# Moving triangular and compressed masks from TensorE to GpSimd, with panel loads between them, weighted filling and half-panel gates at the start

**Profiler page.** The page is one execution under the profiler, slowest core; times in us unless marked ns, Lnnn a source line. Parts: engine busy times, 40 slices in busy tenths (PEclk is TensorE's granted clock), DMA queues, the critical chain, the costliest instruction groups (busy, mean ns, idle before and its releaser), DMA issues.

```text
span 1992.1 us, 32467 instructions; the slowest of 8 cores (1983.7 to 1992.1 us)
## 1 busy us (share of the span) xinstructions
PE 1927.6 (97%) x12186; PEld 1090.1 (55%) x12186; DVE 553.5 (28%) x1484; ACT 571.8 (29%) x971; POOL 201.9 (10%) x235
## 2 busy tenths in 40 slices
PE   4899999999999999999999999999999999999998
PEld 2444465575566567666444555555444444444687
DVE  4420014224324323534111333322211111111225
ACT  3321216545555555554212000111100011111013
POOL 0101101001000100001111111111111111111200
PEclk9899999999999999999999999999999999999999
DMA  9926523213211411134766565656565565655974
GB/s 215 226 43 81 65 29 44 22 22 37 29 23 23 43 22 23 23 43 65 90 80 80 69 85 65 85 70 80 64 84 73 76 84 65 84 76 73 247 102 160
DMA packets 242104, 147.90 MB, mean 74 GB/s; under 512 B 39456, under 2 KB 236448, under 8 KB 238752
## 3 DMA queue, kind: packets, MB, share of 16 engines
q0 software_dynamic: 235760, 110.50, 44.7%
q1 hardware_dynamic: 6192, 35.31, 5.2%
HBM read 247.89 MB, written 8.39 MB: 129 GB/s over the span
## 4 chain that ended last, share of the span: by engine, by line
PE 91%; DMA 3%; DVE 2%; ACT 2%; issue 1%; DVEq 0%; POOL 0%; ACTq 0%; SPq 0%; POOLq 0%
PE psum L366 91%; DMA sb_pan<-w_in 1%; DMA sb_KV<-w_in 1%; DMA sb_R<-xctx 1%; DMA sb_KV<-xctx 1%; ACT sb_pT L706 0%; PE psum L377 0%; DVE sb_oc L883 0%; ACT sb_oc L685 0%; ACT sb_R L615 0%; DVE sb_R L791 0%; DVE sb_obf L936 0%; DVE sb_oc L936 0%; ACT sb_pT L703 0%; DVE sb_sm L874 0%
## 5 line engine op out<-in xcount | busy, mean ns | idle before, releaser
L366 PE MATMUL psum<-sb_hT,sb_pan 128*128 128x512 bf16 (+2 forms) x4096 | 880.5, 364 | 7.6 <-DVE sb_hT L800 5.2
L366 PEld LDWEIGHTS psum<-sb_hT,sb_pan 128*128 128x128 bf16 x4096 | 398.1, 98 | 415.5 <-issue 16.8
L366 PE MATMUL psum<-sb_hT,sb_KV 128*128 128x512 bf16 (+2 forms) x2048 | 409.5, 361 | 0.0
L366 PE MATMUL psum<-sb_R,sb_KV 128*128 128x512 bf16 (+1 forms) x1328 | 318.5, 348 | 3.1 <-ACT sb_oc L685 1.2
L366 PEld LDWEIGHTS psum<-sb_hT,sb_KV 128*128 128x128 bf16 x2048 | 200.4, 98 | 202.7 <-issue 2.5
L706 ACT ACTIVATE sb_pT<-psum 128x512 bf16<-128x512 f32 x392 | 233.5, 597 | 253.4 <-PE psum L366 251.8
L626 ACT ACTIVATE sb_KV<-psum,sb_cA 128x512 f32<-128x512 f32 (+2 forms) x144 | 92.5, 642 | 689.6 <-PE psum L366 689.6
L1059 POOL DMA_DIRECT2D sb_pan<-w_in x116 | 101.9, 887 | 1013.7 <-PE psum L366 992.3
L366 PEld LDWEIGHTS psum<-sb_R,sb_KV 128*128 128x128 bf16 x1328 | 129.8, 98 | 73.0 <-issue 5.6
L366 PE MATMUL psum<-sb_KV,sb_pT 128*128 128x129 bf16 x1728 | 168.8, 220 | 0.3 <-ACT sb_pT L706 0.3
L366 PEld LDWEIGHTS psum<-sb_KV,sb_pT 128*128 128x128 bf16 x1728 | 131.3, 98 | 65.2 <-issue 1.5
(11 more groups left out here) (106 smaller groups left out, 1088.1 us busy)
## 6 DMA issues: line engine op xcount, KB each, us to landing
sb_pan<-w_in POOLq DMA_DIRECT2D x82, 512.0 KB, 7.3
sb_KV<-w_in POOLq DMA_DIRECT2D x54, 512.0 KB, 7.4
sb_R<-xctx SPq DMA_DIRECT2D x8, 1024.0 KB, 10.1
sb_KV<-xctx SPq DMA_DIRECT2D x8, 1024.0 KB, 15.0
sb_pan<-w_in POOLq DMA_DIRECT2D x32, 256.0 KB, 5.8
sb_pan<-p_conv POOLq DMA_DIRECT2D x16, 512.0 KB, 7.1
sb_KV<-p_attn POOLq DMA_DIRECT2D x16, 512.0 KB, 6.7
sb_hT<-xctx SPq DMA_DIRECT2D x8, 1024.0 KB, 13.2
```

The costliest lines, as they stand in the source:

```text
L366: return pe.matmul(out, lhsT=lhsT, rhs=rhs, start=start, stop=stop, skip_group_check=True)
```

**Starting point.**

| what | value |
|---|---|
| time, median of 3 runs | 1992.01 us (1992.0 to 1994.23) |
| profiled execution: its time, span of its slowest core | 1993.64 us, 1992.1 us |
| TensorE busy | 1927.6 us (97%) |
| VectorE, ScalarE, GpSimd busy | 553.5, 571.8, 201.9 us |
| TensorE busy in 0 to 25, 25 to 50, 50 to 75, 75 to 100, 100 to 150 us | 5.60, 14.93, 22.31, 20.82, 50.00 us |
| DMA busy share in those stretches | 0.94, 0.89, 0.99, 1.05, 0.23 |
| granted TensorE clock in those stretches | 1.00, 0.89, 0.84, 0.86, 1.00 |
| TensorE busy in the six stretches of 100 us from 300 to 900 us | 97.99, 97.36, 99.95, 97.29, 98.70, 97.85 us |
| TensorE waits for VectorE `sb_selb` L907 (selection), 290 to 960 us | 4.8 us in 6 waits |
| GpSimd's issue of one panel transfer into `sb_pan` | 887 ns, 116 times |

**Task.**

```python
hn = rmsnorm(x, norm_g); proj = hn @ w_in + b_in          # 2048 x 2048 @ 2048 x 19504
kcb, vcb = compress_blocks(kc, ...), compress_blocks(vc, ...)   # 127 blocks of 32, stride 16
o_cmp, p_cmp = compressed_attention(q, kcb, vcb)           # mask: block end <= t
idx = select_blocks(p_cmp, S)                              # top 8 of 32 blocks of 64 keys
o_sel = selected_attention(q, ks, vs, idx)                 # mask: key <= t
o_win = window_attention(q, kw, vw)                        # mask: t - 512 < key <= t
o_attn = gb0 * o_cmp + gb1 * o_sel + gb2 * o_win
y_attn = (o_attn * silu(z_attn)) @ p_attn
y_conv = (short_conv(u, c_b, c_c) * silu(z_conv)) @ p_conv
out = final_rmsnorm(x + (gm0 * y_attn + gm1 * y_conv) @ w_o)
```

**Modification.** Three matmul masks and their tables go. GpSimd zeroes the masked exponentials in place by position, and issues the panel loads between these operations in one program order. The fill is spread with weights (2.0 for the first two query tiles of a group, 1.5 for the third, 1.0 after), not evenly. The first four panels get a semaphore for their first half; the gates between x tiles and panels use it, and the transposes of x tiles 8 to 15 and their statistics come later in their engines' orders. A Square on a dummy value runs first on ScalarE, and the value additions of tiles 8 to 15 on VectorE come after a few of its waits.

```diff
-X_BEHIND = (4, 8, 10, 12)
+X_BEHIND = {4: 0, 8: 3}
+FIRST_PANELS = 4
 def fill_plan(...)
+    unit = upto[-1] / sum(chunks[i].n for i in fill)
...
+        weight = [2.0, 2.0, 1.5, 1.0, 1.0, 1.0, 1.0, 1.0]
+        plans = [fill_plan(chunks, fills[g], [weight[u % 8] for u, j in items[group0[g]:group0[g + 1] - 6]])
+        def edge(it):
+            u, j = items[it]
+            ql = 2 * (u % 8) + 1
+            br, kt = unit_items(u)[j]
+            return "lo" if kt == ql else "hi" if br == 2 and kt == ql - 4 else None
...
             def panel_ready(i):
+                    if k < FIRST_PANELS:
+                        pe.wait_ge(d_half[k], 16)
-            later = {1: (4, 5, 6, 7), 3: (8,), 5: (9,), 7: (10,), 9: (11,), 11: (12,), 12: (13,), 13: (14,), 15: (15,)}
+            later = {1: (4, 5, 6, 7), 9: (8,), 10: (9,), 11: (10,), 12: (11,), 13: (12,), 14: (13,), 15: (14,), 17: (15,)}
...
             def cmp_scores(u):
-                mm(ps, kcbT[:, g, :], qT[...], True, False)
-                mm(ps, cB[0:127, CB_ID:CB_ID + 127], cmpb[...].to_broadcast([127, 4, 128]), False, True).then_inc(s_sc, 1)
+                mm(ps, kcbT[:, g, :], qT[...], True, True).then_inc(s_sc, 1)
             def cmp_values(u, k, heads):
-                pe.wait_ge(s_sa, sa_at["cs", u])
+                pe.wait_ge(s_cut, cut_at["cs", u])
             def score(it):
-                if edge is not None:
-                    t = mm(ps, ident, edge.unsqueeze(1).to_broadcast([128, 4, 128]), False, True)
             def values(it):
-                pe.wait_ge(s_sa, sa_at["item", it])
+                if edge(it):
+                    pe.wait_ge(s_cut, cut_at["item", it])
+                else:
+                    pe.wait_ge(s_sa, sa_at["item", it])
...
 def pool_program(pool):
+            def load(k):
-                    pool.wait_ge(s_xn, (4, 8, 10)[k - 1])
+                if k == 0:
+                    pool.wait_ge(d_x[0], 16)
+                elif k == 1:
+                    pool.wait_ge(d_x[2], 32)
+                elif k <= 3:
+                    pool.wait_ge(d_half[k - 1], 16)
+            def cut(it):
+                pool.wait_ge(s_sa, sa_at["item", it])
+                pool.affine_select(out=p, in_=p, pattern=[[0, 4], [1 if lo else -1, 128]], compare_op=ALU.is_ge,
+                                   fill=0.0, base=0 if lo else -1, channel_multiplier=-1 if lo else 1).then_inc(s_cut, 1)
+            def cmp_cut(u):
+                pool.wait_ge(s_sa, sa_at["cs", u])
+                pool.affine_select(out=p, in_=p, pattern=[[0, 4], [1, 128]], compare_op=ALU.is_ge, fill=0.0,
+                                   base=128 * (2 * qt + 1) - 31, channel_multiplier=-16).then_inc(s_cut, 1)
...
+            for it, (u, j) in enumerate(items):
+                if it + 2 < len(items) and edge(it + 2):
+                    cut(it + 2)
+                if cmp_at(u, j):
+                    cmp_cut(u + 1)
+                for i in filled(u, j):
+                    upto = i + 1
+                while k < len(panels) and after[k] is not None and after[k] < upto:
+                    load(k)
+                    k += 1
 def sp_program(sp):
-                    sp.wait_ge(d_pan[X_BEHIND.index(tt)], 32)
+                    sp.wait_ge(d_half[X_BEHIND[tt]], 16)
```

More of the change, by code:

```diff
@@ L42 @@
 CB_ID = 0
[L43 to L47, removed]
+CB_E = 128
+CB_AGG = CB_E + 2048
 CB_N = CB_AGG + 32
@@ L156, in plan_panels, with fill_plan @@
         before = [j for j in range(k) if panels[j].slot == p.slot]
-        loads.append(sum(2 * len(panels[j].src) for j in before + [k]))
+        loads.append(sum((2 if j >= FIRST_PANELS else 1) * len(panels[j].src) for j in before + [k]))
         after.append(last[before[-1]] if before else index.get(p.after))
     return panels, chunks, index, first, loads, after, fills
[L162 to L170, removed]
+def fill_plan(chunks, fill, weights):
+    plan = [[] for _ in weights]
+    upto = list(itertools.accumulate(weights))
+    unit = upto[-1] / sum(chunks[i].n for i in fill)
+    at, s = 0, 0
+    for i in fill:
+        lo = 0
+        for kc in range(16):
+            while s + 1 < len(plan) and (at + chunks[i].n * (kc + 0.5) / 16) * unit > upto[s]:
+                if kc > lo:
+                    plan[s].append((i, lo, kc))
+                    lo = kc
+                s += 1
+        plan[s].append((i, lo, 16))
+        at += chunks[i].n
     return plan
@@ L263, in build_program @@
         ident = cB[:, CB_ID:CB_ID + 128]
-        tri_lo = cB[:, CB_TLO:CB_TLO + 128]
-        tri_hi = cB[:, CB_THI:CB_THI + 128]
         Emat = cB[:, CB_E:CB_E + 2048].rearrange("p (k c) -> p k c", k=16)
-        cmpb = cB[:, CB_CMP:CB_CMP + 1024]
         F1e4 = cC[:, 0:256].rearrange("p (q j) -> p q j", q=8)
@@ L276, in build_program @@
         d_pan = [sem("d_pan%d" % i) for i in range(len(pan))]
+        d_half = [sem("d_half%d" % k) for k in range(FIRST_PANELS)]
         d_fg, d_out = sem("d_fg"), sem("d_out")
@@ L281, in build_program @@
         s_mm, s_ea, s_ed = sem("s_mm"), sem("s_ea"), sem("s_ed")
+        s_warm = sem("s_warm")
         s_hb, s_hid, s_w2, s_cb = sem("s_hb"), sem("s_hid"), sem("s_w2"), sem("s_cb")
         s_gs = sem("s_gs")
-        s_sc, s_sa, s_pv, s_cch = sem("s_sc"), sem("s_sa"), sem("s_pv"), sem("s_cch")
+        s_sc, s_sa, s_cut, s_pv, s_cch = (sem("s_" + n) for n in ("sc", "sa", "cut", "pv", "cch"))
         s_fs, s_fw = sem("s_fs"), sem("s_fw")
@@ L311, in build_program @@
         group0 = [item0[8 * g] for g in range(5)]
-        plans = [fill_plan(chunks, fills[g], group0[g + 1] - group0[g] - 6) for g in range(4)]
+        weight = [2.0, 2.0, 1.5, 1.0, 1.0, 1.0, 1.0, 1.0]
+        plans = [fill_plan(chunks, fills[g], [weight[u % 8] for u, j in items[group0[g]:group0[g + 1] - 6]])
+                 for g in range(4)]
         def selects(u):
             return u < 32 and u % 8 >= 2
+        def edge(it):
[3 more added lines that the diff above has]
+            return "lo" if kt == ql else "hi" if br == 2 and kt == ql - 4 else None
         def cmp_at(u, j):
@@ L352, in build_program @@
         sa_at = {key: n + 1 for n, key in enumerate(ring)}
+        cuts = [("cs", 0), ("item", 1)]
+        for it, (u, j) in enumerate(items):
+            cuts += [("item", it + 2)] * (it + 2 < len(items) and edge(it + 2) is not None)
+            cuts += [("cs", u + 1)] * cmp_at(u, j)
+        cut_at = {key: n + 1 for n, key in enumerate(cuts)}
         chain0 = [0] + list(itertools.accumulate(15 if selects(u) else 7 for u in range(32)))
@@ L505, in cmp_scores @@
                 ps = ring_bank(("cs", u))[0:127, 0:512].rearrange("p (h q) -> p h q", h=4)
[L506 to L509, removed]
+                mm(ps, kcbT[:, g, :], qT[:, 4 * g:4 * g + 4, qt * 128:(qt + 1) * 128], True, True).then_inc(s_sc, 1)
             def cmp_values(u, k, heads):
-                pe.wait_ge(s_sa, sa_at["cs", u])
+                pe.wait_ge(s_cut, cut_at["cs", u])
                 ps = ring_bank((k, u))
@@ L533, in score @@
                 select = br == 1 and selects(u) and kt != ql
-                edge = tri_lo if kt == ql else tri_hi if br == 2 and kt == ql - 4 else None
-                t = mm(ps, (kTb if br == 1 else kwT)[:, g, kt * 128:(kt + 1) * 128], rq, True, not select and edge is None)
+                t = mm(ps, (kTb if br == 1 else kwT)[:, g, kt * 128:(kt + 1) * 128], rq, True, not select)
                 if select:
                     t = mm(ps, Emat[:, kt, :], selbT[:, par, :].unsqueeze(1).to_broadcast([128, 4, 128]), False, True)
-                if edge is not None:
-                    t = mm(ps, ident, edge.unsqueeze(1).to_broadcast([128, 4, 128]), False, True)
                 t.then_inc(s_sc, 1)
@@ L618, in stat_ops @@
                                bias=EPS).then_inc(s_rms, 1)
+            act.wait_ge(s_warm, 1)
+            act.activation(out=gtmp[:, 1:2], in_=gtmp[:, 0:1], func=AF.Square)
             for tt in range(8):
@@ L665, in act_program @@
             for n, i in enumerate(of_seg("kc", "vc")):
-                if n < 16 and n % 2 == 0:
-                    stat_ops(8 + n // 2)
+                if 8 <= n < 16:
+                    stat_ops(n)
                 by_phase(i)
@@ L804, in gained @@
                         op=ALU.mult).then_inc(s_hn, 1)
+            dve.memset(gtmp[:, 0:1], 0.0).then_inc(s_warm, 1)
             normed(0)
@@ L857, in dve_program @@
             compressed_out("w1v", 1)
-            for tt in range(16):
+            for tt in range(8):
                 both_values(index["vv", tt, 0])
@@ L979, in conv @@
                                       op=ALU.mult).then_inc(s_cv, 1)
+            for tt in range(8, 16):
+                both_values(index["vv", tt, 0])
             chain(0)
@@ L1043, in pool_program @@
             pool.dma_start(out=ident, in_=cBd[:, CB_ID:CB_ID + 128]).then_inc(d_id, 16)
-            for k, p in enumerate(panels):
```

(48 more changed lines are left out.)

**Outcome.** Faster: a run takes 0.61% less time than it did.

The changed kernel takes 1980.56 us (median; before in the same runs 1992.81 us): ratio 0.9939, 95% interval 0.9926 to 0.9952, so 12 us (0.6%) faster. Some executions fell in a slower state (here one of four, 2343.7 us); the medians count them, which raises them by 0.4 us at most, and the ratios leave them out. The profiled execution has a span of 1979.3 us on its slowest core, core 4 (1992.1 us before, core 7).

A forecast was written before the change was run, and what follows sets the result against it. The prediction took TensorE, busy 97% of the span, to bound the kernel, with DMA the limit at the start. It summed 1992 - 26 - 4 - 9 + 3 = 1956 us, with a range of 1942 to 1972 us.

The forecast's parts named there:

- 26 (masks): In attention: 120 mask matmuls leave TensorE at about 0.215 us each, removing 26 us.
- 4 (weights): In attention: the weighted fill takes back most of the 4.8 us TensorE waits for the selection, minus 4 us.
- 9 (start): At the start: panels 1 and 2 before x tile 8 let the ninth product begin sooner, counted as 9 us.
- 3 (loads on GpSimd that delay selects): On GpSimd: loads, at 0.89 us an issue, delay some selects; charged as plus 3 us.
- The selects fit into the slack between exp and values: In attention: a select of about 1 us fits the 2.5 us between exp and values, even for two successive masked items.
- The strongest way to slower: In attention: 4 us selects make masked pairs overrun by some 4 us in 32 units, about 2084 us; chance of slower 0.10.

**Why the prediction was wrong.**

It forecast 1956 us, in a range of 1942 to 1972 us, as 1992 - 26 (masks) - 4 (weights) - 9 (start) + 3 (loads on GpSimd that delay selects). The measured time is 1980.6 us. The direction was right, the size a third of the forecast, and 0.6% counts as the same time where faster begins at 2%; that had a chance of 0.03.

- The masks leave TensorE, 120 matmuls of 0.215 us, 26 us: right. The time in which TensorE works at full clock in attention fell from 674.4 to 650.4 us, 24 us. (TensorE idled 0.05 to 2.7 us in each 100 before, not 1 to 3; that changes nothing.)
- The selects fit into the slack between exp and values, and only loads delay some of them, 3 us: this is the step that failed, and the main cause of the shortfall. One masked item late in a unit showed 2.5 us between exp and values, and the prediction took that slack for all 120 selects. A select takes 0.64 us, less than the 1 us assumed, and only three of 120 began behind a load. But the compressed scores at the start of a group have no such slack: exp, select and values follow one another, and TensorE stood 1.1 us there in each of the last three groups. In the trace of the kernel before it already waited 0.3 us there, for the exp alone, so the lack of slack was to be seen. With the selects left out, and nothing else changed, the kernel took 1966.9 us instead of 1980.6: they cost 13.6 us. On the slowest core 7.5 us less waiting and 5.1 us less time lost to TensorE's clock went with them; the clock, which falls to half after such gaps, was not in the sum at all.
- The weights, which move more of the filling to the start of a group, bring 4 us of waits for the selection: wrong. Against even shares, in the kernel with the selects, they shorten the first three groups by 6.2 us together and lengthen the fourth by 5.8 us; with even shares in all groups the kernel took 1980.8 us, the same as with the weights. In the fourth group the filling is the convolution, whose long operations on VectorE then stand in front of the selection; TensorE waited 3.2 and 2.8 us and on the slowest core went to half clock after both. With even shares in the fourth group alone the kernel took 1974.3 us. The prediction read the waits for the selection as a lack of filling, and did not ask what the filling costs VectorE.
- With both taken away, no selects and even shares in the fourth group, attention was 23.8 us shorter than before, and the kernel took 1964.1 us: the two account for the whole gap in attention.
- The start, where panels come before x tiles, brings 9 us: too much. The new start alone measured 1989.4 us against 1993.3, 3 to 4 us. The 9 us were read from the slowest core of one execution, where TensorE waited 4.2 us for a late x tile and ran without a wait only from 83.1 us on. Four of the eight cores had no such wait and started attention at 263.0 to 263.9 us; all cores of the changed kernel start it at 262.9 to 264.6 us. So only the late cores had anything to gain, and all cores of the changed kernel in turn wait 2.3 us at 117 us, which the sum did not have.
- The strongest way to slower, a select of 4 us, did not come: the longest on the slowest core took 1.6 us.

Of the 24 us that are missing, the selects thus account for about 11 (13.6 instead of 3), the start for 5 to 6, the weights for 4 and the masks for 2. The 12 us measured are 6.9 us of attention, where 24 us of matmuls went and 17 came back, 3 to 4 us of the new start, and about 2 us that no run assigns.

**What to carry to other kernels.**

Slack has to be read where the chain is shortest, not at an instance that is easy to find: one operation added between producer and consumer shows up whole at the few places with nothing else to do. Before work is moved forward in time, ask which engine consumes its result, and what stands behind it in that engine's order. A saving on a saturated engine is kept only if its gaps do not grow, since on TensorE a gap of one to three microseconds can be paid twice, the second time in clock (here up to 8.5 us over attention). A figure read from the slowest core has to be looked up on the others too: what only some cores lose may be all that there is to gain.

**What the runs showed of the hardware.**

- The granted clock can fall after waits that are short: at the start of the second group (core 4 of the changed kernel) no wait was longer than 1.1 us, with TensorE idle for 1.6 us in all from 444 to 448 us, and the clock then stood at 0.50, which cost another 1.7 us. It is not the length of the wait alone that decides. In the kernel without selects two cores met the same two waits (about 3.0 and 2.5 us), and one of them kept its clock. The busy times and granted clock by stretch (engine busy in turn, then the clock, DMA share and GB/s), first core 4, then core 7, of that kernel:

```profile
803.00:808.00 5.00, 4.83 (x29) 3.11 (x30) 2.87 (x11) 0.96 (x2) 0.00 (x0) 0.69 0.00 0
...
803.00:808.00 5.00, 4.43 (x36) 3.01 (x35) 2.48 (x8) 1.56 (x3) 0.00 (x0) 1.00 0.01 3
```

  The fourth group took 173.8 us on the first and 171.6 us on the second.
- GpSimd and VectorE slow each other. A select takes 0.64 us (median), but 1.19 us where it began 0.05 us after the start of a VectorE operation of 0.75 us (L989; at 823.18 us), and up to 1.57 us; VectorE's L909 takes 0.28 us (at 807.88 us) and 0.71 us where it began inside a select (at 833.13 us). The Trainium skill says, in "SBUF — State Buffer", section "Who interferes with whom", that a VectorE instruction with two inputs in SBUF contends with a GpSimd instruction that reads SBUF, and that when VectorE works in a mode that takes two ports, whoever issues first gets the shared pair of ports for its whole instruction while the other blocks. L909 has two inputs in SBUF; in which mode L989 worked no run here shows. The two pairs of rows agree with a pair of ports held by the earlier operation: the later one took 0.55 us longer where 0.70 us was left of the earlier one, and 0.43 us longer where 0.57 us was left.
